# A decoder trunk on eight cores: rotation and head sums of the first mixer as four quadrant products, and one head's copies on VectorE

## The chip, the cores and the metric

The kernel runs on all eight cores of one Trainium2 chip. Each core executes the same program on its own 128 prompt tokens and one sample. The time is the device time of the slowest core in microseconds (us). The engines are named as in the profile: PE is TensorE's matmul, PEld its weight load, DVE is VectorE, ACT is ScalarE, POOL is GpSimd and SP is the queue that starts most loads.

## The reference

Two layers of a decoder in fp32. The first layer (mixer A) attends in three groups of 8 heads with windows and dilations (128, 1), (512, 4) and (2048, 16) and merges the groups by their softmax denominators. The second layer (mixer B) attends over a window of 128. Each layer ends in a convolutional feed-forward net. The change is in the preparation of queries and keys in mixer A and in its attention:

```python
q = rope(rms_norm(qkv[:, :, 0, g], q_g[g]), pos)
k = rope(rms_norm(qkv[:, :, 1, g], k_g[g]), pos)
x1, x2 = xf[..., :half], xf[..., half:]
return jnp.concatenate([x1 * cos - x2 * sin, x2 * cos + x1 * sin], axis=-1).astype(x.dtype)
p, lse = softmax_lse(s)
o = jnp.einsum('nbgrqk,nbkgd->nbqgrd', p.astype(v.dtype), vb)
```

`rms_norm` divides each head's 64 features by the root of their mean square. The kernel does it after the rotation, since the factor is one number per token and head.

## The kernel before

Features lie on the 128 partitions, tokens on the free axis. A chunk of 128 features holds two heads of 64, so mixer A works through four pairs of heads (p = 0 to 3). For each pair, 12 pieces of queries or keys are projected (`PIECES`, line 186; 128, 256 or 260 tokens each). A main product is 8 chunks of the model dimension times three fp32r products of split operands (lines 572 to 574).

What follows a piece is the same each time. ScalarE evicts it twice (kind "ev"): its square to `sq` (line 1092) and its values with the norm's gain to `qg` (line 1093). TensorE then issues the step "aux" (lines 945 to 960): two fp32 products of 128 by 128, one with `rot32`, which swaps the halves of each head with a sign, into PSUM bank ROT, and one with `blk32`, ones in two diagonal blocks, into bank SSQ: the sum of squares of the own head on all of its 64 partitions. `rot32` has nothing outside these two blocks either. ScalarE makes the factor from the sums (kind "rt": Ln, line 1100, then Exp, line 1102), GpSimd multiplies by the cosines (line 1230), VectorE multiplies the rotated values by the sines, adds and scales (lines 1154, 1158, 1166). There are 48 such steps.

A pair is attended to in eight tiles (`TILES`, line 242): four residues of 65 queries, the last one with the sample, times two heads; tile n is residue n // 2, head n % 2. Scores of one tile lie in two PSUM banks (BX, BY; `score_parts`, line 891); each score product contracts the 64 partitions of its head, and the products for two neighbouring tiles, which are of different heads, are issued in turns (lines 999 to 1007). VectorE masks and takes the maximum in two parts (kinds "mx", line 1175, and "sc", line 1184), ScalarE exponentiates ("ex", line 1125), VectorE scales ("sm", line 1208). TensorE turns the shares ("tr", lines 1029 and 1032; for the sample tile also "tz", line 1036), and `probs_out` (line 1061) copies them from PSUM to SBUF: 455 columns (line 1068), a small rest (line 1069), and for the sample tile 195 columns of shares of old keys (line 1071). The values times shares ("pv", line 1057) use 128 rows and 64 columns of the array. The sample's old keys have a product of their own ("zc", line 1015), which waits until the scores in the same bank have been masked.

The order of all this is written out once (`mixer_a_order`, line 246), and every engine goes through the same list and issues what is its own:

```python
for n in range(NPIECE):
    piece_begins(p + 1, n)
    order.extend(values_times_shares(p, n))
    order.extend(turn(p, n - 2))
    order.extend(scores_over(p, n - 1))
    piece_goes_on(p + 1, n, following, scores_both(p, n) + scale(p, n - 1))
```

`turn` is tr, (tz), cp, (cz), where cp and cz are the copies. `scores_over` is sc of its tile, mx of the next one, zc for the sample tile, ex. `piece_goes_on` is aux of the piece before, the next main product, then `scores_both` and sm, and rt. So pair p is attended to while pair p + 1 is projected (`pair_with_next`, line 359). The last pair has no pair behind it (`pair_alone`, line 376); there TensorE issues idle products (`keep_clock`, line 610) between its steps. `values` (line 280) projects the values of two pairs at a time. After mixer A the residual h is loaded by SP (line 1354) and the A output is projected (`aout_pe`, line 1363).

Of the kernel before, what the change touches and what calls it, by code (L numbers as in the profile page):

```python
# [23 lines left out]
ACT = mybir.ActivationFunctionType  # L24
# [8 lines left out]
HD = 64  # L33
# [378 lines left out]
def build(nc, a, outs):  # L412
    with ExitStack() as ctx:
# [31 lines left out]
        eps = sb("eps", [P, 1])  # L445
# [4 lines left out]
        ps = ctx.enter_context(nc.psum_tensor("ps", [P, 8, 512], F32))  # L450
        ident, ones, blk32, rot32 = [cst[:, P * e:P * e + P] for e in range(4)]
        blk, rot = head_ops[:, 0, :], head_ops[:, 1, :]
        ROT, SSQ, BX, BY, BT, BO = 2, 3, 4, 5, 6, 7
# [311 lines left out]
        def start_pe(pe):  # L765
# [7 lines left out]
        s1_ready, aux_done, rot_read, ln_done, r_ready, s1_sum, roped = [  # L773
            sem(f"qk_{x}") for x in ("s1", "aux", "rot_read", "ln", "r", "sum", "roped")]
# [5 lines left out]
        pt_old_out = sem("a_pt_old_out")  # L780
        pt_out, pv_done, o_out, o_hi_ready, o_lo_ready = [
            sem(f"a_{x}") for x in ("pt_out", "pv", "o_out", "o_hi", "o_lo")]
# [3 lines left out]
        sq0, sq1, qg0, qg1, s1a, s1b, s2, rr = carve(temps, *[NQ] * 8)  # L786
        sq, qg = [sq0, sq1], [qg0, qg1]
# [62 lines left out]
        def kq_views(buf, of, i):  # L850

            what, g, where, n = PIECES[i]
            if g == 2 and what == "k":
                return region(buf[:, K2_AT:K2_AT + W], where), shaped(of[:, 0:n], where)
            if what == "q":
                at = Q_AT + NQ * g
            elif where == "own":
                at = K1_OWN if g else K0_AT + P
            else:
                at = {"edge": K0_AT, "mid0": K1_AT, "mid1": K1_AT + 2 * P}[where]  # L860
            return buf[:, at:at + n], of[:, 0:n]
# [47 lines left out]
        def mixer_a_pe(pe):  # L909
# [7 lines left out]
            for step in ORDER:  # L917
                kind, p = step[0], step[1] if len(step) > 1 else None
                if kind in ("main", "v"):
# [4 lines left out]
                    for k in range(KC):  # L924
                        if kind == "main":
                            u = kq_unit(p, i)
                            wait_first(u)
                            where, n = PIECES[i][2:]
                            mm = product(pe, shaped(ps[:, job % 2, 0:n], where), [x[:, k, :] for x in w_parts(u, P)],
                                         [region(x[:, k, :], where) for x in (xh_a, xl_a)], k == 0, k == KC - 1)  # L930
# [6 lines left out]
                        elif p == 0:  # L937

                            wait_normed(pe, z_left if g and tile < 4 else z_right, k)
                        mm = product(pe, ps[:, job % 2, 0:VW], [value_columns(hi, k, i) for hi in (True, False)],  # L940
                                     [x[:, k % 4, :] for x in w_parts(u, VW)], k == 0, k == KC - 1)
# [3 lines left out]
                elif kind == "aux":  # L945
                    t = NPIECE * p + step[2]
                    n = PIECES[step[2]][3]
# [7 lines left out]
                    if step[2] == 0:  # L955

                        pe.wait_ge(vs_out, 2 if p == 3 else 1)
                    for bank, m, of in ((ROT, rot32, qg), (SSQ, blk32, sq)):
                        mm = pe.matmul(ps[:, bank, 0:n], m, of[t % 2][:, 0:n], start=True, stop=True)  # L959
                    mm.then_inc(aux_done, 1)  # L960
                elif kind == "small":
                    g = step[2]
# [16 lines left out]
                elif kind in ("sx", "ss"):  # L979
                    r, h = step[2:]  # L980
# [27 lines left out]
                elif kind == "zc":  # L1008
                    r, h = step[2:]
# [51 lines left out]
        def probs_out(eng, copy, step, done):  # L1061

            kind, p, r, h = step
            eng.wait_ge(turned, TURNED.index(step) + 1 + (kind == "tr" and r == SAMPLE_TILE))
            if p:
                eng.wait_ge(pv_done, tile_count(p - 1, r) + 1)
            if kind == "tr":
                copy(pt[:, r, :, h, :], ps[:, BT, 0:7 * NR].rearrange("p (b c) -> p b c", b=7))
                copy(pt_small[:, r, h, :], ps[0:12, BO, SMALL_AT:OLD_AT]).then_inc(done, 1)
            else:  # L1070
                copy(pt_old[:, :, h, :], ps[:, BO, OLD_AT:OLD_AT + 3 * NR].rearrange("p (b c) -> p b c", b=3)).then_inc(done, 1)

        def mixer_a_act(act):
            for step in ORDER:
                kind, p = step[0], step[1] if len(step) > 1 else None
                if kind == "w":
                    split_w_hi(act, p)
                    copy_cache(act, p - 6)
                elif kind == "left_mm":
                    norm_rsqrt(act, z_left)  # L1080
                elif kind == "left":
                    norm_hi(act, z_left, p)
                elif kind == "ev" and p == "kq":
                    p, i = step[2:]
                    t, job, n = NPIECE * p + i, job_no("main", p, i), PIECES[i][3]
                    act.wait_ge(proj_full, job + 1)
                    if t >= 2:

                        act.wait_ge(aux_done, t - 1)
                        act.wait_ge(s1_ready, t - 1)  # L1090
                    g = PIECES[i][1] + (3 if PIECES[i][0] == "k" else 0)
                    act.activation(sq[t % 2][:, 0:n], ps[:, job % 2, 0:n], ACT.Square)
                    act.activation(qg[t % 2][:, 0:n], ps[:, job % 2, 0:n], ACT.Copy, scale=head_g[:, g:g + 1]) \  # L1093
                        .then_inc(proj_out, 1)
                elif kind == "rt":
                    t, n = NPIECE * p + step[2], PIECES[step[2]][3]
                    act.wait_ge(aux_done, t + 1)
                    if t:
                        act.wait_ge(roped, t)
                    act.activation(rr[:, 0:n], ps[:, SSQ, 0:n], ACT.Ln, bias=eps[:], scale=1.0 / HD).then_inc(ln_done, 1)  # L1100
                    act.wait_ge(ln_done, t + 1)
                    act.activation(rr[:, 0:n], rr[:, 0:n], ACT.Exp, scale=-0.5).then_inc(r_ready, 1)
                elif kind == "ev":
                    blk, t = step[2:]
                    job, slot = job_no("v", blk, t), VALUES[t][2]
                    act.wait_ge(proj_full, job + 1)
                    if blk and t == 0:

                        act.wait_ge(pv_done, 4 * BLOCK_PAIRS * blk)
                        act.wait_ge(v_stored, 32 * blk)  # L1110
                    act.copy(vals[:, slot, :], ps[:, job % 2, 0:VW]).then_inc(proj_out, 1)
                elif kind == "sev":
                    act.wait_ge(small_done, NG * (p + 1))
                    act.copy(vals[0:12, V_SMALL, :], ps[0:12, ROT, 0:VW]).then_inc(vs_out, 1)
                elif kind == "kc":
                    act.wait_ge(ck_turned, p + 1)
                    if p:
                        act.wait_ge(scored, 10 * p)
                    act.copy(kc[:].rearrange("p g c -> p (g c)"), ps[:, BT, 0:NG * P]).then_inc(ck_out, 1)
                elif kind == "ex":  # L1120
                    r, h = step[2:]
                    slot, last = tile_no(p, r, h) % 2, r == 3
                    act.wait_ge(masked, scores_no("zc" if last else "sc", p, r, h) + 1)
                    m = low[0:NR, slot, 1 + last:2 + last]
                    act.activation(s_all[:, slot, :], s_all[:, slot, :], ACT.Exp, bias=m, scale=-1.0,
                                   accum_out=low[0:NR, slot, 3:4]).then_inc(exped, 1)
                    if last:
                        act.activation(s_old[:, h, :], s_old[:, h, :], ACT.Exp, bias=m, scale=-1.0,
                                       accum_out=low[0:NR, slot, 4:5]).then_inc(exped, 1)
                elif kind == "cp":  # L1130
                    probs_out(act, act.copy, ("tr",) + step[1:], pt_out)
                elif kind == "cz":
                    probs_out(act, act.copy, ("tz",) + step[1:], pt_old_out)
                elif kind == "pv":
                    act.wait_ge(pv_done, tile_count(p, step[2]) + 1)
                    act.copy(o_a[:, p, :].rearrange("p (j r) -> p r j", r=4)[:, RES[step[2]], :], ps[:, BO, 0:NR]) \
                        .then_inc(o_out, 1)
                elif kind == "os":
                    act.wait_ge(proj_full, len(PRODUCTS))
                    act.wait_ge(o_out, 4 * (p + 1))  # L1140
                    act.copy(o_hi[:, p, :], o_a[:, p, :]).then_inc(o_hi_ready, 1)

        def mixer_a_dve(v):
            v.wait_ge(masks_in, 16)
            v.wait_ge(rope_in, 16)
            for step in ORDER:
# [3 lines left out]
                elif kind == "rt":  # L1150
# [13 lines left out]
                        v.wait_ge(k_stored[p % 2], 16 * NG * (p // 2))  # L1164
                    to, of = kq_views(kq[p % 2], x, step[2])
                    v.tensor_tensor(to, of, kq_views(kq[p % 2], rr[:, 0:n], step[2])[1], ALU.mult).then_inc(roped, 1)  # L1166
                elif kind == "mx":
                    r, h = step[2:]
                    no = tile_no(p, r, h)
# [985 lines left out]
```

## Time and profile before

| What | Value |
|---|---|
| Median of 3 runs | 920.36 us (919.6 to 920.43) |
| The profiled execution | 925.24 us |
| Its span, slowest core (0) | 923.4 us |
| Spans of the eight cores | 899.8 to 923.4 us |
| PE busy | 849.1 us (92%) |
| DVE busy | 442.4 us (48%) |
| ACT busy | 401.1 us (43%) |
| POOL busy | 132.8 us (14%) |
| Line 959 (rotation and head sums), PE | 50.8 us, 192 records |
| Chain that ended last, PE's share | 83% |

The share of busy time is an average over stages with different limits, so what the change is worth is read from its own stage. Matmuls are pipelined, and their ends are modelled by the profiler; what a product costs in a row of products is the distance of the starts. PEclk is the granted TensorE clock as a share of 2.4 GHz.

### The profile page before, as it was taken

The numbers are of one execution on the slowest core, as the hardware profiler recorded it, in microseconds if no ns is written. First come the engines' busy times: TensorE is split into PE (matmuls) and PEld (weight loads), VectorE is DVE, ScalarE is ACT, GpSimd is POOL, SyncE is SP. The second block draws the span as 40 slices with busy tenths as digits, with TensorE's granted clock in tenths as the row PEclk, the third lists the DMA queues.
The fourth block names the chain that finished last, engine by engine and source line by source line (L and its number), as shares of the span: only waits on it lengthen the run. The fifth ranks groups of instructions, "written<-read, shape, count | busy, mean of one in ns | idle before, by whom it ended". The sixth has DMA issues, their size and how long they took to land.

```text
span 923.4 us, 18255 instructions; the slowest of 8 cores (899.8 to 923.4 us)
## 1 busy us (share of the span) xinstructions
PE 849.1 (92%) x7297; PEld 794.5 (86%) x7297; DVE 442.4 (48%) x1114; ACT 401.1 (43%) x973; POOL 132.8 (14%) x99
## 2 busy tenths in 40 slices
PE   0479989999999999999867999999999899999998
PEld 0379989898898899987766999999999766999998
DVE  2850034554555200655627688888534645344410
ACT  3541235565566202664435666665423534233300
POOL 1640134321333202230020000000000000000000
PEclk9989989999999999999857999999999958999999
DMA  8421174431433602530035455566657920688830
GB/s 237 123 85 55 33 174 130 131 101 36 132 102 91 141 2 70 149 104 15 2 122 178 126 181 184 179 181 207 206 157 227 320 99 1 208 283 297 290 100 16
DMA packets 41342, 126.39 MB, mean 137 GB/s; under 512 B 5495, under 2 KB 12945, under 8 KB 39754
## 3 DMA queue, kind: packets, MB, share of 16 engines
q1 hardware_dynamic: 39626, 113.56, 39.9%
q10 hardware_dynamic: 1536, 11.13, 4.6%
q8 instruction: 59, 0.97, 0.4%
q0 software_dynamic: 96, 0.52, 0.4%
q14 instruction: 25, 0.20, 0.1%
HBM read 121.16 MB, written 15.69 MB: 148 GB/s over the span
## 4 chain that ended last, share of the span: by engine, by line
PE 83%; DMA 4%; DVE 4%; ACT 3%; issue 2%; POOL 2%; SPq 1%; ACTq 0%; DVEq 0%; POOLq 0%
PE ps L572 15%; PE ps L573 15%; PE ps L574 15%; PE ps L1431 9%; PE ps L959 4%; PE ps L1455 4%; DMA w_raw<-in_weights 3%; PE ps L1732 2%; PE ps L1057 2%; PE ps L614 2%; PE ps L1699 2%; PE ps L1001 2%; PE ps L1005 2%; PE ps L1763 2%; PE ps L1029 2%
## 5 line engine op out<-in xcount | busy, mean ns | idle before, releaser
L572 PE MATMUL ps<-xh,w_hi 128*128 128x260 f32 (+3 forms) x720 | 213.6, 297 | 4.5 <-ACT arena L1093 4.3
L573 PE MATMUL ps<-xl,w_hi 128*128 128x260 f32 (+3 forms) x720 | 205.7, 286 | 0.0
L574 PE MATMUL ps<-xh,w_lo 128*128 128x260 f32 (+3 forms) x720 | 205.6, 286 | 0.0
L572 PEld LDWEIGHTS ps<-xh,w_hi 128*128 128x128 f32 x720 | 138.0, 192 | 6.8 <-ACT arena L1093 5.6
L573 PEld LDWEIGHTS ps<-xl,w_hi 128*128 128x128 f32 x720 | 138.1, 192 | 1.0
L574 PEld LDWEIGHTS ps<-xh,w_lo 128*128 128x128 f32 x720 | 137.9, 191 | 0.0
L567 POOL TENSOR_TENSOR w_lo<-w_raw,w_hi 128x1024 fp32r<-128x1024 f32 x26 | 65.3, 2516 | 186.1 <-ACT w_hi L563 186.1
L563 ACT CAST w_hi<-w_raw 128x1024 fp32r<-128x1024 f32 x61 | 63.2, 1042 | 33.5 <-DMA w_raw<-in_weights 23.7
L1154 DVE TENSOR_TENSOR arena<-ps,rope 128x260 f32<-128x260 f32 (+2 forms) x48 | 19.7, 410 | 92.1 <-PE ps L959 92.1
L572 PE MATMUL ps<-xh,w_more 128*128 128x260 f32 (+1 forms) x224 | 63.5, 283 | 0.0
L573 PE MATMUL ps<-xl,w_more 128*128 128x260 f32 (+1 forms) x224 | 63.5, 283 | 0.0
L574 PE MATMUL ps<-xh,w_more 128*128 128x260 f32 (+1 forms) x224 | 63.3, 282 | 0.0
L572 PE MATMUL ps<-w_hi,xh 128*128 128x256 f32 x160 | 48.2, 301 | 16.1 <-DVE xl L651 15.2
L1431 PE MATMUL ps<-late_f 128*128 128x132 f32 x544 | 61.7, 276 | 0.0
L1431 PEld LDWEIGHTS ps<-late_f 128*128 128x128 f32 x544 | 61.4, 190 | 0.0
L1536 ACT COPY arena<-ps 128x3 f32<-128x3 f32 x88 | 14.4, 164 | 97.7 <-PE ps L1431 52.6
L1230 POOL TENSOR_TENSOR arena<-arena,rope 128x260 f32<-128x260 f32 (+2 forms) x48 | 38.1, 794 | 99.8 <-DVE kq_odd L1166 44.7
L959 PE MATMUL ps<-arena,cst 128*128 128x260 f32 (+2 forms) x192 | 50.8, 387 | 1.0 <-ACT arena L1100 1.0
L567 DVE TENSOR_TENSOR w_lo<-w_raw,w_hi 128x1024 fp32r<-128x1024 f32 x35 | 44.6, 1275 | 12.7 <-ACT w_hi L563 12.6
L1175 DVE CUSTOM_DVE_ANT_0 arena<-ps,mask_a,top 65x396 f32<-65x396 f32 x32 | 20.0, 624 | 57.7 <-PE ps L1005 48.7
L572 PEld LDWEIGHTS ps<-w_hi,xh 128*128 128x128 f32 x160 | 31.1, 194 | 19.1 <-DVE xl L651 9.2
L1379 DVE TENSOR_TENSOR arena<-arena,ps 128x260 f32<-128x260 f32 (+3 forms) x32 | 11.2, 356 | 73.4 <-PE ps L1455 35.7
(193 smaller groups left out, 1922.3 us busy)
## 6 DMA issues: line engine op xcount, KB each, us to landing
w_raw<-in_weights SPq DMA_DIRECT2D x75, 512.0 KB, 4.5
late_f<-in_weights SPq DMA_DIRECT2D x64, 512.0 KB, 5.6
arena<-in_weights SPq DMA_DIRECT2D x51, 512.0 KB, 4.6
out_cache<-in_cache ACTq DMA_DIRECT2D x23, 356.0 KB, 3.9
arena<-in_x SPq DMA_DIRECT2D x8, 258.0 KB, 11.2
arena<-in_x SPq DMA_DIRECT2D x8, 256.0 KB, 11.9
out_v_a<-arena SPq DMA_DIRECT2D x2, 1024.0 KB
out_cache<-in_cache ACTq DMA_DIRECT2D x7, 292.0 KB, 4.7
```

What stands on the lines that cost most here:

```text
L563: act.copy(ring_hi[a_slot(u)], raw(u)).then_inc(w_hi_ready, 1)
L567: eng.tensor_tensor(ring_lo[a_slot(u)], raw(u), ring_hi[a_slot(u)].bitcast(F32), ALU.subtract).then_inc(w_lo_dve if lo_on_dve(u) else w_lo ...
L572: pe.matmul(out, w[0], x[0], start=first, stop=False)
L573: pe.matmul(out, w[0], x[1], start=False, stop=False)
L574: return pe.matmul(out, w[1], x[0], start=False, stop=last)
L614: pe.matmul(ps[:, bank, 0:2 * P], blk, head_ops[:].rearrange("p a n -> p (a n)"), start=True, stop=True)
L959: mm = pe.matmul(ps[:, bank, 0:n], m, of[t % 2][:, 0:n], start=True, stop=True)
L1154: v.tensor_tensor(shaped(s2[:, 0:n], where), shaped(ps[:, ROT, 0:n], where), region(rope[:, 1, :], where), ALU.mult).then_inc(rot_read, 1)
L1175: v.tensor_tensor_reduce(s[:, 0:SX], ps[0:NR, BX, 0:SX], mask_a[:, S_A * r:S_A * r + SX], scale=-SCALE, scalar=top[0:NR], op0=ALU.add, op1 ...
L1230: pool.tensor_tensor(shaped(s1[t % 2][:, 0:n], where), shaped(qg[t % 2][:, 0:n], where), region(rope[:, 0, :], where), ALU.mult) \
L1431: mm = pe.matmul(ps[:, i % 4, 0:z.n], late_w(u)[:, k, :], z.x[:, k, :], start=k == 0, stop=k == KC - 1)
L1455: mm = pe.matmul(ps[:, 4 + n % 4, 0:z.m], late_w(u)[:, b, :], z.f[:, c, :], start=c == 0, stop=c == FC - 1)
```

## The change

In each aux step, the two products of 128 by 128 become four of 64 by 64: for each head h, its rotation from the rows of the head to the same partitions of bank ROT, and its sum of squares from the same rows to the other head's partitions of bank SSQ. ScalarE's Ln is issued twice, once for each head, and reads the sums at the other head's partitions and writes the factor at the own ones. The copies of turned shares (cp, cz) are issued by ScalarE for head 0 only and by VectorE for head 1.

```diff
-                    for bank, m, of in ((ROT, rot32, qg), (SSQ, blk32, sq)):
-                        mm = pe.matmul(ps[:, bank, 0:n], m, of[t % 2][:, 0:n], start=True, stop=True)
+                    for h in range(2):
+                        own, other = [slice(HD * e, HD * e + HD) for e in (h, 1 - h)]
+                        pe.matmul(ps[own, ROT, 0:n], rot32[own, own], qg[t % 2][own, 0:n], start=True, stop=True)
+                        mm = pe.matmul(ps[other, SSQ, 0:n], blk32[own, own], sq[t % 2][own, 0:n], start=True, stop=True)
                     mm.then_inc(aux_done, 1)
...
-                    act.activation(rr[:, 0:n], ps[:, SSQ, 0:n], ACT.Ln, bias=eps[:], scale=1.0 / HD).then_inc(ln_done, 1)
+                    for h in range(2):
+                        own, other = [slice(HD * e, HD * e + HD) for e in (h, 1 - h)]
+                        ins = act.activation(rr[own, 0:n], ps[other, SSQ, 0:n], ACT.Ln, bias=eps[own], scale=1.0 / HD)
+                    ins.then_inc(ln_done, 1)
...
-                elif kind == "cp":
+                elif kind == "cp" and step[3] == 0:
                     probs_out(act, act.copy, ("tr",) + step[1:], pt_out)
-                elif kind == "cz":
+                elif kind == "cz" and step[3] == 0:
                     probs_out(act, act.copy, ("tz",) + step[1:], pt_old_out)
...
+                elif kind == "cp" and step[3] == 1:
+                    probs_out(v, v.tensor_copy, ("tr",) + step[1:], pt_out)
+                elif kind == "cz" and step[3] == 1:
+                    probs_out(v, v.tensor_copy, ("tz",) + step[1:], pt_old_out)
```

The last four lines stand in VectorE's pass over the order (`mixer_a_dve`), behind its "rt". The order itself is unchanged.

## Rows read from the trace of the kernel before

**Rows 1.** Busy time by stage (us), instructions in brackets, granted clock, DMA share, GB/s.

```profile
core 0: us, PE busy (x) PEld busy (x) DVE busy (x) ACT busy (x) POOL busy (x), PEclk, DMA share, GB/s
178.00:238.00 60.00, 59.33 (x590) 53.78 (x588) 31.81 (x84) 34.87 (x88) 15.73 (x13) 1.00 0.28 83
430.00:456.00 26.00, 21.57 (x266) 17.98 (x265) 15.44 (x44) 11.47 (x29) 0.00 (x0) 1.00 0.01 2
456.00:478.00 22.00, 14.93 (x128) 12.38 (x127) 7.37 (x17) 8.16 (x21) 4.81 (x2) 0.51 0.16 51
```

**Rows 2.** Waits of TensorE, 178 to 430 us: total, times, longest.

```profile
PE ps L1015 <- DVE low L1184: 0.9, 3, 0.3
```

**Rows 3.** Groups by line and shape: busy us, mean ns, idle time before.

```profile
L959 PE MATMUL ps<-arena,cst 128*128 128x260 f32 x96 | 26.6, 400 | 0.0
...
L1100 ACT ACTIVATE arena<-ps,eps 128x260 f32<-128x260 f32 x24 | 11.1, 464 | 14.7 <-PE ps L959 12.8 <-DVE kq_even L1166 1.8
...
L1791 DVE COPY arena<-ps 128x176 f32<-128x176 f32 x12 | 3.9, 328 | 0.0
```

**Rows 4.** Timeline of TensorE, product to scores to aux: start us, duration us.

```profile
240.81 0.28 PE L573 MATMUL ps<-xl,w_hi 128*128 128x260 f32 x1
240.93 0.28 PE L574 MATMUL ps<-xh,w_lo 128*128 128x260 f32 x1
241.14 0.32 PE L1001 MATMUL ps<-kq_odd 64*65 64x128 f32 x1
241.15 0.43 PE L1005 MATMUL ps<-kq_odd 64*65 64x260 f32 x1
241.30 0.38 PE L1001 MATMUL ps<-kq_odd 64*65 64x128 f32 x2
241.42 0.38 PE L1005 MATMUL ps<-kq_odd 64*65 64x260 f32 x1
...
241.99 0.27 PE L1005 MATMUL ps<-kq_odd 64*65 64x128 f32 x1
242.18 0.71 PE L959 MATMUL ps<-arena,cst 128*128 128x128 f32 x4
...
242.85 0.28 PE L573 MATMUL ps<-xl,w_hi 128*128 128x256 f32 x1
```

**Rows 5.** Timeline of TensorE round three aux steps.

```profile
132.15 1.04 PE L959 MATMUL ps<-arena,cst 128*128 128x260 f32 x4
...
133.14 0.28 PE L573 MATMUL ps<-xl,w_hi 128*128 128x260 f32 x1
...
247.31 1.10 PE L959 MATMUL ps<-arena,cst 128*128 128x260 f32 x4
...
248.36 0.28 PE L573 MATMUL ps<-xl,w_hi 128*128 128x256 f32 x1
...
278.76 1.14 PE L959 MATMUL ps<-arena,cst 128*128 128x260 f32 x4
...
279.86 0.28 PE L573 MATMUL ps<-xl,w_hi 128*128 128x256 f32 x1
```

**Rows 6.** Timeline of all engines at tiles 5 and 6 of a pair.

```profile
277.15 0.75 DVE L1184 CUSTOM_DVE_ANT_0 arena<-ps,mask_a,low 65x512 f32<-65x512 f32 x1 [1.08 <-PE ps L1001]
277.45 0.22 PE L1032 MATMUL ps<-cst,arena 65*12 65x65 f32 x1
277.71 0.54 ACT L1068 COPY arena<-ps 128x455 f32<-128x455 f32 x1 [1.49 <-PE ps L1032]
...
277.83 0.62 DVE L1175 CUSTOM_DVE_ANT_0 arena<-ps,mask_a,top 65x396 f32<-65x396 f32 x1
277.96 0.87 PE L1015 MATMUL ps<-kc,kq_odd 64*65 64x128 f32 x6 [0.29 <-DVE low L1184]
```

**Rows 7.** Timeline of all engines in the last pair, tiles 1 to 3.

```profile
440.52 0.54 ACT L1068 COPY arena<-ps 128x455 f32<-128x455 f32 x1 [1.42 <-PE ps L1032]
...
440.65 0.62 DVE L1175 CUSTOM_DVE_ANT_0 arena<-ps,mask_a,top 65x396 f32<-65x396 f32 x1
...
441.43 0.29 PE L1001 MATMUL ps<-kq_odd 64*65 64x128 f32 x1 [0.18 <-DVE low L1175]
```

## The prediction

> **What bounds the kernel now.** I read the sums by stage first. The change touches mixer A alone, and there from 118 us, where the first query and key pieces begin, to about 478 us. In the stretch 178 to 238 TensorE is busy for 59.33 of 60 us, VectorE for 31.81 and ScalarE for 34.87 [rows 1]; the two other stretches in which a pair of heads is attended to while the next pair is projected read alike. The list of TensorE's waits from 178 to 430 us agrees: its only wait for VectorE is that of the product of the old keys (line 1015) for the masked maximum (line 1184), three times, 0.9 us in all [rows 2]. So TensorE is the bound up to 430 us, and a microsecond taken from its queue there is a microsecond of the kernel, as long as nobody makes it wait. From 430 to 456 us, where the last pair is attended to alone, it is busy for 21.57 of 26 us and a chain of all three engines sets the pace.
>
> **The quadrants.** Each of the 48 aux steps now issues a rotation and a head-sum product of 128 by 128. An fp32 product leaves two records (two passes): 24 steps of 260 columns, two products each, make 96 [rows 3]. A pass of 128 columns takes 0.11 us, one of 260 therefore 0.22, and a step four of them in a row. After the change it is eight passes in four quadrants, two in each, half the time if the four run together. The nearest rows are the scores (lines 1001 and 1005), which use the two row halves of the array alternately. There line 1005 starts at 241.15, 0.01 us after line 1001, and takes 0.27 us to its second pass at 241.42, while line 1001 goes on beside it at 241.30 [rows 4]. So halves run side by side in fp32, and line 1057 does it with column halves: 32 passes of 65 columns. Quadrants combine both; no row shows four together. I take four together, the other end is a rival.
>
> One thing speaks against four together. The trace shows two row halves at once only where they write different PSUM banks, and here the two rotations write one bank from different row halves. The Trainium skill, page "TensorEngine Tiling (Array Packing)", section "Gotcha 1: PSUM Pressure", says that different row tiles cannot access the same PSUM bank simultaneously. If that holds between different partitions of the bank too, two quadrants run at a time; that is the second rival's price.
>
> **What the quadrants cost.** Passing from whole-array products to halves has a price of its own. Into the halves: product to product is 0.12 us (240.81 to 240.93), product to first score 0.21 (240.93 to 241.14), so 0.09 of wait, and the first pass of 128 columns takes 0.16 instead of 0.11 (241.14 to 241.30), 0.05 more. Out of them: 0.19 instead of 0.11 to the first aux pass (241.99 to 242.18), 0.08, and from there to the second main product 0.67, where four passes and one product make 0.56, so 0.11 more [rows 4]. Together 0.14 in and 0.19 out. I take the same 0.33 for quadrants, since a passage between ways of dividing the array is what both have in common; the ends are nothing and twice that.
>
> A new step of 260 columns, from its first pass to the second main product: 0.27 and 0.22 for the passes, 0.02 for four starts, 0.19 out, 0.12 for the first main product, 0.82. Where the step follows turned shares there is also the 0.09 of entry, 0.91 against 1.05 now (247.31 to 248.36): 0.14 saved. Where it follows the old keys' product, TensorE is in halves already: 0.82 against 1.10 (278.76 to 279.86), 0.28 saved. Where it follows a main product: 0.91 against 0.99 (132.15 to 133.14), 0.08 saved [rows 5]. A step of 128 columns: 0.16, 0.11, 0.02, 0.19, 0.12 make 0.60 against 0.67, 0.07 saved [rows 4].
> Count, for each of the last three pairs: six steps after turned shares (0.84), three after old keys or after values times shares (0.84), one short one and two after main products (0.23): 1.9, three times 5.7. Of the three 0.28 I strike one per pair, since the next turn waits for scaled shares of VectorE and finds them no sooner: 0.8 off, 4.9. The first pair has 12 steps after main products, 1.0 at most and nothing at least, since that stretch also waits for weights; I take 0.4. Saved: **5.3 us**.
>
> **What moves to VectorE.** The 16 copies of turned shares of head 1 (and four of old shares) leave ScalarE. Beside the halved Ln this is no gain there: one more Ln per step, 0.46 us each [rows 3], 48 times, at most 22 us, against 16 copies of 0.54 and their small ones. ScalarE has 25 of 60 us free [rows 1], so both are hidden, except at a pair's end, where the next main product waits for Ln, Exp and the eviction behind it; there the shorter step pays for the longer Ln, and I take 0 (bounds 0 and 0.46 for each of three).
> On VectorE a copy of 455 columns lies between 0.33 us (176 columns, line 1791) [rows 3] and 0.75 (512 columns, line 1184) [rows 6]; by columns between the two, 0.68. With the small copy issued behind it the next instruction starts about 0.70 after the first copy's start. VectorE has 28 of 60 us free [rows 1], so its sum hides too. The place does not. The copy stands in the written order ahead of VectorE's next masked maximum (the step sc), which waits for nothing of it. Queued behind the copy's wait for the transposes are sc, mx and, for the sample tile, zc; TensorE waits for all three.
> Two places pay. First, tile 6 of each pair (the sample tile, head 0): TensorE issues the transposes of tile 5 (head 1), then the old keys' product, which waits for sc of tile 6. Today line 1184 starts at 277.15, beside the transposes, and line 1015 at 277.96, 0.81 later. The last transpose starts at 277.45 and its copy at 277.71 [rows 6]. After the change the copy starts at 277.71, sc at 278.41, line 1015 at 279.22: 1.26 later, TensorE idle. Three pairs: 3.8 us. In the other iterations of these stretches a full main product of about 2.9 us (24 times 0.12) stands between the transposes and the next wait, so 1.26 hides.
> Second, the last pair has no products to hide behind. The copy starts at 440.52; today mx (line 1175) starts at 440.65 and the scores that wait for it at 441.43 [rows 7]. After the change sc starts at 441.22, mx 0.68 behind it (as 277.83 is behind 277.15 [rows 6]) at 441.90, the scores 0.78 behind mx, as today, at 442.68: 1.25 later. It happens for tiles 1 and 3, and for tile 5 at the old keys' product: 3.7 us. The tile behind these scores is turned after them on TensorE, so nothing gives it back, and the load of h, the A output and everything later move by as much.
>
> **Sum.** Minus 5.3, plus 3.8, plus 3.7: 2.2 us slower. The profiled execution took 925.24 us (span 923.4, the rest around it), 4.9 above the median of the runs; its difference on the median 920.36 gives **922.6 us**. About 0.2% (1.8 us) is what a measurement of this kernel can tell from no change.
>
> **Rivals.** *Cheap passages, faster.* If going into and out of quadrants costs little, each of 33 long steps in the last three pairs saves up to 0.43: with the first pair 17 us, less 7.5, 911; with half of the passages' price, 917. It decides below about 0.24 us of passage per step. For it: quadrant weights have 64 columns. Against it: every passage the trace has shows its wait [rows 4].
> *Quadrants not together, slower.* Two at a time, a step has four passes again and the passages come on top: about 0.3 for each of 45 steps, 13 us, with 7.5 of stalls 941. The trace shows what is nearest the other way, halves side by side, and line 1001 starting its second pass at 241.30 after line 1005's first, so a waiting pass holds up no other half [rows 4].
> The Trainium skill, page "TensorE: Matmul & The Clock Gate", section "The mechanism", says that matmuls keep program order in start and end; the rows contradict it, since both passes of the first line 1001 come earlier in the program than line 1005.
> In strict order the eight passes would take five slots, 1.09 us for 0.88, and the kernel some 950.
> *The clock falls earlier.* In 430 to 456 the granted clock is 1.00 (2.4 GHz), in 456 to 478 it is 0.51, mostly 1.2 GHz, after TensorE had begun to wait [rows 1]. The change adds three gaps of 1.2 us. If the fall comes some 13 us earlier, half of that stretch, TensorE's 10.8 us of work in it take up to twice as long; the filling products of the clock, up to half of it, stand beside other waits, and of the rest I take most, 4 us more: 926.6.
>
> **How the numbers follow.** Forecast 0.47 (its own range 920 to 926), earlier fall 0.17, cheap passages 0.24, quadrants apart 0.12. The range 914 to 930 leaves out the last case and the far end of the third. Faster by over 0.2%: 0.22 from the third and a little of the first; within 0.2%: 0.2, the low end of the forecast and the high end of the third; slower: the rest, 0.58.
>
> **What would show it.** In the changed trace: aux passes starting four within about 0.05 us and the second four 0.27 later; 0.8 to 0.9 from the first of them to the second main product; line 1015's wait three times near 1.5 us; in the last pair scores 1.2 us later after tiles 1 and 3. It is wrong if the passes start in pairs, if the main product follows the quadrants without the 0.19, or if line 1015 waits as little as now.

## The result and the profile after

The changed kernel took **935.93 us** (median of 10 runs, 934.08 to 939.61), the kernel before 920.24 on the same chip (10 runs, 918.45 to 922.08): a ratio of **1.0174**, 95% interval 1.0157 to 1.0191. That is 15.7 us slower where 2.2 were forecast, and above the range. Runs in which the cores of one die were disturbed are left out of every ratio below; in the table of stages the rows "hidden copies only" and "first pieces whole too" are from such runs, and the four cores of the other die alone give the three stages within 0.2 us of these rows, and 48.3 and 52.4 us for the last pair. The profiled execution of the changed kernel took 934.08 us (span 932.3, on core 4).

The code moved a little: the rotations and head sums of the quadrants are now lines 960 and 961, the two Ln line 1104, the scores 1003 and 1007, the old keys' product 1017, the transposes 1031 and 1034, the copies 1070 and 1071, the masked maxima 1184 (first part) and 1193 (second).

The sums by stage of the changed kernel, core 4, to be held against [rows 1]:

```profile
core 4: us, PE busy (x) PEld busy (x) DVE busy (x) ACT busy (x) POOL busy (x), PEclk, DMA share, GB/s
...
178.00:238.00 60.00, 57.33 (x600) 48.42 (x600) 32.56 (x84) 36.14 (x83) 15.30 (x14) 0.94 0.28 80
...
430.00:456.00 26.00, 20.40 (x211) 16.86 (x212) 14.13 (x39) 10.81 (x26) 0.68 (x1) 0.93 0.02 6
456.00:478.00 22.00, 14.73 (x153) 11.73 (x151) 11.22 (x35) 9.12 (x22) 0.11 (x1) 0.76 0.01 1
```

TensorE is idle for 2.7 of 60 us where it was idle for 0.7, and the granted clock, 1.00 there before, is 0.94. TensorE's timeline on core 0, turned shares to aux step to main product, which answers to [rows 4, 5]:

```profile
248.42 0.22 PE L1034 MATMUL ps<-cst,arena 65*12 65x65 f32 x1
248.57 0.43 PE L960 MATMUL ps<-arena,cst 64*64 64x260 f32 x1
248.58 0.43 PE L961 MATMUL ps<-arena,cst 64*64 64x260 f32 x1
248.58 0.43 PE L960 MATMUL ps<-arena,cst 64*64 64x260 f32 x1
248.59 0.43 PE L961 MATMUL ps<-arena,cst 64*64 64x260 f32 x1
248.84 0.38 PE L960 MATMUL ps<-arena,cst 64*64 64x260 f32 x1
...
249.17 0.39 PE L572 MATMUL ps<-xh,w_hi 128*128 128x260 f32 x1
249.40 0.28 PE L573 MATMUL ps<-xl,w_hi 128*128 128x260 f32 x1
```

The first passes of all four quadrants start within 0.02 us, the second ones 0.27 later, and from the first pass to the second main product it is 0.83 us.

All engines on core 4 at tiles 5 and 6 of a pair, which answers to [rows 6]:

```profile
274.51 0.22 PE L1034 MATMUL ps<-cst,arena 65*12 65x65 f32 x1
274.77 0.63 DVE L1070 COPY arena<-ps 128x455 f32<-128x455 f32 x1 [1.49 <-PE ps L1034]
...
275.45 0.73 DVE L1193 CUSTOM_DVE_ANT_0 arena<-ps,mask_a,low 65x512 f32<-65x512 f32 x1
...
276.12 0.61 DVE L1184 CUSTOM_DVE_ANT_0 arena<-ps,mask_a,top 65x396 f32<-65x396 f32 x1
...
276.24 1.54 PE L1017 MATMUL ps<-kc,kq_odd 64*65 64x128 f32 x6 [1.51 <-DVE low L1193]
```

The copy of head 1 stands ahead of the masked maximum, as its place in the written order says; from the last transpose to the old keys' product it is 1.73 us, before it was 0.51. In the list of TensorE's waits on core 4, 178 to 430 us, this is the first line, 4.5 us where [rows 2] have 0.9:

```profile
PE ps L1017 <- DVE low L1193: 4.5, 3, 1.5
```

What follows the stall was in no term of the sum. Three windows of the same core round it:

```profile
272.00:276.10 4.10, 2.73 (x31) 2.23 (x29) 2.47 (x6) 2.02 (x5) 2.62 (x2) 1.00 0.70 202
276.10:282.90 6.80, 6.66 (x33) 5.56 (x34) 3.70 (x13) 3.75 (x9) 0.44 (x1) 0.50 0.28 80
282.90:290.00 7.10, 7.10 (x85) 5.81 (x85) 1.46 (x5) 2.83 (x8) 0.74 (x1) 1.00 0.00 0
```

TensorE was idle for 1.4 us before 276.1; then the granted clock is 0.50 (1.2 GHz) for 6.8 us, in which TensorE is busy nearly throughout, and 1.00 again behind them. It recurs behind 18 of the 24 stalls (three pairs on eight cores), 14 times for 3.4 us and four times for 6.8; behind the other six the clock stayed at 2.4 GHz. In the kernel before no core shows half clock between 178 and 430.

In the last pair VectorE's queue reads as forecast [rows 7]. The timeline of core 4:

```profile
447.15 0.63 DVE L1070 COPY arena<-ps 128x455 f32<-128x455 f32 x1 [0.47 <-PE ps L1034]
447.83 0.73 DVE L1193 CUSTOM_DVE_ANT_0 arena<-ps,mask_a,low 65x512 f32<-65x512 f32 x1
448.50 0.61 DVE L1184 CUSTOM_DVE_ANT_0 arena<-ps,mask_a,top 65x396 f32<-65x396 f32 x1
...
449.27 0.29 PE L1003 MATMUL ps<-kq_odd 64*65 64x128 f32 x1 [1.39 <-DVE low L1184]
```

The scores start 2.12 us after the copy, before it was 0.91.

**Stages.** For all eight cores I took the starts of the evictions of the pieces (Square on ScalarE, line 1094, before 1092). Stage 0, 1, 2 reaches from the first to the last piece that is projected while pair 0, 1, 2 is attended to; "values" from the last piece of stage 1 to the first of stage 2; "last pair" from the last piece to the last copy of an output. Means over the cores of the profiled executions in us; in brackets the time at half clock in them, where there is any:

| kernel | stage 0 | stage 1 | values | stage 2 | last pair |
|---|---|---|---|---|---|
| before | 62.44 | 62.45 | 61.02 | 64.89 | 49.49 (15.6) |
| changed | 64.19 (3.8) | 64.57 (2.6) | 61.32 (1.7) | 66.22 (3.0) | 57.05 (26.6) |
| quadrants alone (second run) | 61.28 | 61.65 | 61.15 (0.9) | 63.73 | 51.12 (20.6) |
| copies alone (second run) | 64.46 (1.7) | 65.42 (3.8) | 61.01 | 67.47 (3.0) | 56.36 (25.5) |
| copies behind the maxima | 61.27 | 62.46 | 61.23 (1.7) | 63.70 | 52.36 (23.9) |
| stalls filled | 62.51 | 63.33 | 61.73 (2.6) | 65.02 | 52.73 (8.5) |
| no copy ahead of tile 6 | 61.32 | 62.09 | 61.36 (1.7) | 63.70 | 56.23 (25.9) |
| hidden copies only | 61.34 | 63.32 | 61.76 (3.0) | 63.70 | 49.50 (15.4) |
| halved Ln alone | 63.06 | 63.07 | 61.41 (0.9) | 65.47 | 50.34 (15.7) |
| last piece whole | 61.28 | 61.85 | 60.42 | 63.70 | 51.50 (20.8) |
| first pieces whole too | 61.49 | 62.73 | 60.51 (0.4) | 63.91 | 52.41 (22.8) |
| and idle products | 61.49 | 62.83 | 60.41 (0.4) | 64.07 | 52.38 (11.8) |

The mean span of the eight cores goes from 913.0 to 924.5 us between the two profiled executions, 11.5: 5.2 in the three stages, 7.6 in the last pair, 0.3 at the values, and 1.6 less in all the rest. The times of the profiled executions differ by 8.8 (925.24 and 934.08); that of before lay 4.9 above the median of its runs, that of after 1.9 below, and 8.8, 4.9 and 1.9 make the 15.6 between the medians.

### The profile page after: what moved, and what is told of

Same layout as the page of the kernel before. It is cut to its first block, busy times and chain, and to the rows that moved or that the text cites. A ratio compares the mean times of both kernels' runs of the same rounds, so it can differ in the third digit from the quotient of the medians.

```text
span 932.3 us, 18687 instructions; the slowest of 8 cores (916.5 to 932.3 us)
## 1 busy us (share of the span) xinstructions
PE 846.9 (91%) x7489; PEld 775.9 (83%) x7489; DVE 454.8 (49%) x1150; ACT 416.0 (45%) x985; POOL 130.0 (14%) x99
## 4 chain that ended last, share of the span: by engine, by line
PE 44%; DVE 2%; ACT 1%; issue 1%; DMA 1%; POOL 1%; SPq 0%; ACTq 0%; DVEq 0%
PE ps L1440 8%; PE ps L573 7%; PE ps L572 7%; PE ps L574 7%; PE ps L1464 4%; PE ps L1741 2%; PE ps L1708 2%; PE ps L1945 2%; PE ps L1772 2%; PE ps L614 1%; DMA arena<-in_x_own 1%; PE ps L1754 1%; PE ps L1716 1%; POOL w_more L567 1%; PE ps L1727 0%
## 5 line engine op out<-in xcount | busy, mean ns | idle before, releaser
L567 POOL TENSOR_TENSOR w_lo<-w_raw,w_hi 128x1024 fp32r<-128x1024 f32 x26 | 63.4, 2445 | 184.3 <-ACT w_hi L563 184.3
L1440 PEld LDWEIGHTS ps<-late_f 128*128 128x128 f32 x544 | 61.4, 190 | 0.0
L1130 ACT ACTIVATE arena<-arena,low 65x908 f32<-65x908 f32 x32 | 33.7, 1053 | 56.4 <-DVE low L1193 36.4
L1159 DVE TENSOR_TENSOR arena<-ps,rope 128x260 f32<-128x260 f32 (+2 forms) x48 | 19.6, 408 | 78.0 <-PE ps L961 77.9
L1104 ACT ACTIVATE arena<-ps,eps 64x260 f32<-64x260 f32 (+2 forms) x96 | 44.5, 463 | 18.6 <-PE ps L961 16.6
## 6 DMA issues: line engine op xcount, KB each, us to landing
arena<-in_x SPq DMA_DIRECT2D x8, 256.0 KB, 12.1
```

The source lines that it names most:

```text
L567: eng.tensor_tensor(ring_lo[a_slot(u)], raw(u), ring_hi[a_slot(u)].bitcast(F32), ALU.subtract).then_inc(w_lo_dve if lo_on_dve(u) else w_lo ...
L1104: ins = act.activation(rr[own, 0:n], ps[other, SSQ, 0:n], ACT.Ln, bias=eps[own], scale=1.0 / HD)
L1159: v.tensor_tensor(shaped(s2[:, 0:n], where), shaped(ps[:, ROT, 0:n], where), region(rope[:, 1, :], where), ALU.mult).then_inc(rot_read, 1)
L1440: mm = pe.matmul(ps[:, i % 4, 0:z.n], late_w(u)[:, k, :], z.x[:, k, :], start=k == 0, stop=k == KC - 1)
```

## The experiments

My theory after the result, S: the quadrants do what was forecast; the copies on VectorE make the loss, by the stalls and by the half clock behind them. The rivals, Q in each expectation, differ from run to run. The four chips on which these kernels ran differ by up to 1.2% for the kernel before, so ratios are to the kernel before on the same chip, and the table above is read for the stages.

**Either part alone.** The quadrants alone: all copies stay on ScalarE.

```diff
-                elif kind == "cp" and step[3] == 0:
+                elif kind == "cp":
                     probs_out(act, act.copy, ("tr",) + step[1:], pt_out)
...
-                elif kind == "cp" and step[3] == 1:
-                    probs_out(v, v.tensor_copy, ("tr",) + step[1:], pt_out)
```

> Quadrants and the halved Ln stay, all copies of turned shares go back to ScalarE. Theory S (the copies stand ahead of the masked maximum on VectorE, TensorE idles, and behind that idle time the clock falls): no stall before line 1017 beyond 0.5 us, no low clock at 200 to 210, 275 to 285 and 400 to 412 us, and the 5.3 us of the forecast for the quadrants, 914 to 917. Rival Q (quadrant steps themselves give the array less to do, so the clock falls on their account): the low stretches stay and the time is 924 to 930.

> The quadrants alone once more (all copies on ScalarE), for an interval on the whole time. Theory S: at full clock they save 4.7 us, and some 3 of these go back where the clock falls at the values and in the last pair, so that 1 to 3 us stay: ratio 0.9965 to 0.999. Rival Q: they give back all or more, ratio 1.000 to 1.004.

Measured: 920.83 and 923.25 us the first time, beside a median of 920.37 before; the second time a ratio of 0.9998 (0.9978 to 1.0018), which lies between S and Q. The eight cores' mean span was 911.2 us, the kernel before's 912.9 (medians over the runs): 1.7 us won on the mean core, nothing on the slowest.

The copies alone: the kernel before with the branches for head 1 on VectorE.

```diff
-                elif kind == "cp":
+                elif kind == "cp" and step[3] == 0:
                     probs_out(act, act.copy, ("tr",) + step[1:], pt_out)
...
+                elif kind == "cp" and step[3] == 1:
+                    probs_out(v, v.tensor_copy, ("tr",) + step[1:], pt_out)
```

> The products are whole again, as before the change, with one Ln; only the copies of head 1 are on VectorE. Theory S: the stalls (7.5 us) and the clock that falls behind them, some 13 us in the changed kernel, without the quadrants' gain: 936 to 943, with low clock behind the old keys' product in the pairs. Rival Q: only the stalls, 927 to 929, and no low clock before 440 us.

> The copies of head 1 on VectorE alone once more, with the steps of before, for an interval on the whole time. Theory S: they make the whole loss and a little more than it, ratio 1.013 to 1.020. Rival Q: a part of the loss, a third or more, belongs to the two changes together; ratio 1.011 or less.

Measured: 935.05 and 935.92 us, then a ratio of 1.0130 (1.0099 to 1.0162), 12.0 us, at the edge of S. The mean span is 926.7 us, 13.8 above before. The stall is the changed kernel's, in TensorE's waits on core 3 of the second run:

```profile
PE ps L1015 <- DVE low L1188: 4.5, 3, 1.5
```

On the mean core 13.8 less 1.7 make 12.1, beside the 11.5 of the changed kernel (one execution of either kernel); on the slowest core 12.0 and 0 leave about 3.7 of its 15.7, which these runs don't assign (its own runs were on another chip).

**The copy two instructions later.** VectorE issues the copy behind the two masked maxima; tile 7, which has none behind it, stays.

```diff
-                    probs_out(v, v.tensor_copy, ("tr",) + step[1:], pt_out)
+                    behind_mx.append(step)
+                    if step[2] == SAMPLE_TILE:
+                        copy_behind()
...
                 elif kind == "mx":
...
+                    copy_behind()
```

> As the changed kernel, but VectorE issues its copy of the turned shares behind the masked maxima sc and mx instead of ahead of them (tile 7 as it was). Theory S: both stalls go, the clock stays up in the pairs, and ScalarE is rid of the copies: 911 to 916, about 22 us below the changed kernel. Rival Q: the stalls go (7.5 us) and the falls stay: 926 to 930.

Measured: ratio 1.0025 (0.9949 to 1.0102), 921.76 to 927.26 us. The list of waits on core 4 has the wait for line 1193 back at the size of before:

```profile
PE ps L1017 <- DVE low L1202: 0.9, 3, 0.3
```

No core shows half clock in the stages, and stages 0 and 2 are those of the quadrants alone. So in these stages not the copies' time on VectorE but their place costs. The last pair takes 51.4 us on seven cores, 51.12 with the quadrants alone; core 4 took 58.9, at half clock for 44. The time itself fell between S and Q.

**The stalls filled.** The stalls stay, and TensorE passes idle products in them: 12 ahead of the old keys' product, and in the last pair 18 in place of 6 behind head 1.

```diff
+                    if h == 0:
+                        done = NPIECE * (p + 1) + 6 if p < PAIRS - 1 else NPIECE * PAIRS
+                        pe.wait_ge(rot_read, done)
+                        keep_clock(pe, ROT, 12)
...
-                        keep_clock(pe, 0, IDLE_FIRST if kind == "sx" else IDLE_TILE)
+                        keep_clock(pe, 0, IDLE_FIRST if kind == "sx" else IDLE_TILE + 12 * step[3])
```

> As the changed kernel with its stalls, but TensorE fills them: 12 idle products of 256 columns before the old keys' product of head 0, and 12 more before the scores behind a tile of head 1 in the last pair. It does nothing for the stalls themselves. Theory S: the clock no longer falls in the pairs and falls later in the last pair, so the time is near the sum of the forecast, 921 to 926. Rival Q: the idle products do not help, 934 to 938.

Measured: ratio 1.0071 (1.0015 to 1.0127), 924.49 to 930.88 us, between the two again. The windows of core 4 for stages 0 and 1:

```profile
178.00:238.00 60.00, 58.80 (x643) 49.96 (x643) 33.52 (x87) 37.14 (x86) 17.05 (x15) 1.00 0.28 81
242.00:303.00 61.00, 59.55 (x657) 50.16 (x655) 37.05 (x92) 40.93 (x91) 22.43 (x16) 1.00 0.41 112
```

The clock stays at 1.00 on every core in the three stages, and stage 0 takes 62.51 us: 1.23 over the quadrants alone, which is the bare stall, and 1.68 under the changed kernel, which is the half clock. The cores of the changed kernel say the same: core 2, whose clock did not fall in stage 0, took 62.51 us there, the five cores with 3.4 us at half clock 63.97 to 64.03, the two with 6.8 us 65.48 and 65.52. The last pair, whose order on VectorE is that of the change, takes 52.73 us with 8.5 at half clock, 4.3 less than the changed kernel's 57.05 with 26.6.

**Where the copy must not stand.** In stages 0 to 2 the one copy ahead of tile 6 goes back to ScalarE; the last pair is the changed kernel's. Then the same with the last pair's copies on ScalarE too.

```diff
-                elif kind == "cp" and step[3] == 1:
+                elif kind == "cp" and step[3] == 1 and (p == PAIRS - 1 or step[2] != 2):
```
```diff
-                elif kind == "cp" and step[3] == 1:
+                elif kind == "cp" and step[3] == 1 and p < PAIRS - 1 and step[2] != 2:
...
-                elif kind == "cz" and step[3] == 1:
+                elif kind == "cz" and step[3] == 1 and p < PAIRS - 1:
```

These two expectations, and the two behind them, give stages between the starts of the exponentials that end the pieces (59.8, 60.1 and 56.4 us for the quadrants alone, medians over the cores), not between evictions.

> The change with one copy of each of the first three pairs back on ScalarE: that of tile 5, which stands on VectorE's queue ahead of the reductions of tile 6. The last pair is as in the change. Theory S: that one copy makes both the stall ahead of the old keys' product and the half clock behind it; pairs 0 to 2 take 59.8, 60.1, 56.4 us (within 0.4) with no half clock, the last pair stays at about 52 us, and the time is 925 to 930 us. Rival Q: the stall goes but the half clock comes from VectorE's other copies or from the quadrants; pairs 0 to 2 take 61 to 62 us with 3.4 us or more at half clock, and the time is 931 to 935 us.

> As the run before, and the last pair's copies back on ScalarE too, so that VectorE copies tiles 1, 3 and 7 of the first three pairs only. Theory S: these are hidden, so all stretches and the time are those of the quadrants alone, 920.5 to 924 us; the difference from the run before, 4 to 7 us, is the last pair's. Rival Q: copies on VectorE cost wherever they are, 926 us or more.

Measured: 1.0095 (1.0057 to 1.0132) and 1.0030 (0.9989 to 1.0072); by exponentials 59.8, 60.4, 56.4 and 59.8, 61.4, 56.4 us. With three of four copies on VectorE stages 0 and 2 have neither stall nor half clock: S. The last pair takes 56.23 with its copies on VectorE and 49.50 without, 6.7 us: S. Stage 1 of the second kernel is longer than S says, and its timeline shows why, on core 5:

```profile
296.22 1.05 ACT L563 CAST w_hi<-w_raw 128x1024 fp32r<-128x1024 f32 x1 [2.91 <-DMA w_raw<-in_weights]
...
297.96 0.39 PE L572 MATMUL ps<-w_hi,xh 128*128 128x256 f32 x1 [2.49 <-ACT arena L1095]
```

At the end of stage 1 ScalarE waits for a transfer of weights, and the eviction queued behind that split holds TensorE for 2.49 us. What the stage wins earlier is in part lost there.

**The second Ln.** The kernel before with its Ln in two halves.

```diff
-                    act.activation(rr[:, 0:n], ps[:, SSQ, 0:n], ACT.Ln, bias=eps[:], scale=1.0 / HD).then_inc(ln_done, 1)
+                    for h in range(2):
+                        own = slice(HD * h, HD * h + HD)
+                        ins = act.activation(rr[own, 0:n], ps[own, SSQ, 0:n], ACT.Ln, bias=eps[own], scale=1.0 / HD)
+                    ins.then_inc(ln_done, 1)
```

> The kernel before with its one Ln of 128 partitions replaced by two of 64 partitions, and nothing else. Theory S: inside the pairs the second Ln is hidden (pairs 0 to 2 stay at 61.7, 61.8, 57.6 us), at the three pair ends it lies on the path: 7.5 becomes 8.0 us, and the stretch with the values grows from 65.1 by 0.4 to 2.0 us, by the larger if the clock falls there; the time is 921.5 to 924 us. Rival Q: hidden everywhere, 919.5 to 921 us with all stretches as before.

Measured: 928.60 and 934.58 us beside a median of 929.86, too few to say anything of the whole; the stages say it: 0.62, 0.62 and 0.58 us more. The 8.0 us between pairs came out as S has it, but it is no cost: the second Ln moves the exponential that I had measured from, and by the evictions nothing changes between the pairs. The cost is inside the stages, where S had none. TensorE's waits for ScalarE, 178 to 430 us on core 0, of this kernel and then of the kernel before:

```profile
PE ps L959 <- ACT arena L1102: 1.9, 2, 1.1
PE ps L572 <- ACT arena L1114: 1.9, 1, 1.9
PE ps L572 <- ACT arena L1093: 1.0, 1, 1.0
```
```profile
PE ps L572 <- ACT arena L1111: 1.3, 1, 1.3
PE ps L959 <- ACT arena L1100: 1.0, 2, 0.7
...
PE ps L572 <- ACT arena L1093: 0.4, 1, 0.4
```

4.8 us for 2.7: where stages 0 and 1, the values and the last pair begin TensorE waited for ScalarE's chain already, and the second Ln lengthens it. The same waits with the quadrants alone (second run, core 5) are as long:

```profile
PE ps L960 <- ACT arena L1104: 2.1, 2, 1.2
PE ps L572 <- ACT arena L1116: 1.8, 1, 1.8
PE ps L572 <- ACT arena L1095: 0.9, 1, 0.9
```

**One Ln where it counts.** The quadrants alone, but with whole-array products and one Ln for the last piece of each pair; then for the first two pieces of pairs 1 to 3 as well (the edit shown, less ScalarE's Ln, which branches in the same way); then with the 18 idle products in the last pair.

```diff
+        def whole(step):
+            return step[2] == NPIECE - 1 or step[1] and step[2] < 2
...
+                    if whole(step):
+                        for bank, m, of in ((ROT, rot32, qg), (SSQ, blk32, sq)):
+                            mm = pe.matmul(ps[:, bank, 0:n], m, of[t % 2][:, 0:n], start=True, stop=True)
```

> The quadrants alone (all copies on ScalarE), but the last piece of each pair keeps the two whole-array products and the one Ln. Theory S: what the quadrants win in the pairs is partly given back at the pair ends, where the second Ln lies on the chain from the last piece's products to the next pair's first product; the stretches between pairs go back from 8.0 to 7.5 us, the stretch with the values from 67.1 to 65.1 with no half clock in it, pairs 0 to 2 stay within 0.2 us of the quadrants alone (59.8, 60.1, 56.4), and the time is 914 to 919 us, below the kernel before. Rival Q: the pair ends don't matter, because another chain ends there; the stretches between pairs stay at 8.0, the values' at 67.1, and the time is that of the quadrants alone, 920.5 to 923.5 us.

> The run with the last piece whole, and pieces 0 and 1 of pairs 1 to 3 whole as well (one Ln each). Times between starts of the evictions of the pieces (Square on ScalarE). Theory S: ScalarE has no free time at a pair's first pieces (shares of the exponentials, Ln, weight split, evictions without a gap), so the second Ln of pieces 0 and 1 makes the first product behind them wait 0.9 us for an eviction; with one Ln there that wait goes, a pair takes 60.7 to 60.9 us (before 62.44, quadrants alone 61.27) and the third of them 63.1 to 63.3; the ratio to the kernel before is 0.994 to 0.997. Rival Q: the two steps lose in the array what ScalarE wins, the pair stays at 61.2 to 61.4, ratio 0.997 to 0.999.

> The run before, and in the last pair 12 more idle products behind each score step of head 1 (18 for 6). Theory S: the time that the last pair loses at half clock (about 20 us of it, of 50) is won back in part: from the last eviction of a piece to the last output copy 47 to 49 us for 50 to 51.5, 8 us or less at half clock; ratio 0.990 to 0.995. Rival Q: the idle products themselves stand in the way of the scores, and what they give back they take; 50 to 52 us, ratio that of the run before.

Measured: 0.9973 (0.9951 to 0.9995), 0.9957 (0.9911 to 1.0003) and 0.9999 (0.9974 to 1.0024). With the last piece whole the three stages stay within 0.2 us of the quadrants alone and the values' stretch has no half clock on any core (the quadrants alone had it on six cores in their first run, on two in the second), the gaps between pairs are 0.2 us shorter by the evictions, and the kernel is, just measurably, faster than before. By the exponentials the stretches between pairs stayed at 8.0 us, where S had 7.5, and the values' fell from 67.1 to 65.5, where S had 65.1. With the first pieces whole, theory S failed: the evictions of pieces 1 to 4 of stage 0 follow each other by 6.97, 4.16 and 6.12 us on the mean core, with the quadrants alone by 7.48, 4.54 and 5.02, and the stage is 0.2 us longer. TensorE's wait for ScalarE at the start of stage 0 (core 6) is 0.4 us before, 0.9 with the quadrants alone, 0.4 with the last piece whole and 0.4 with the first pieces whole too. So one Ln for the last piece had already taken away what there was to win at this place, and the two further whole-array steps cost 0.2 us in the array: that is Q's mechanism, though the stage lies above Q's range. The idle products cut the last pair's half clock from 22.8 to 11.8 us and not its time (52.41 and 52.38): Q.

## Why the prediction was wrong

**The quadrants: right in form, 1.4 us too large.** They run four together and their passages cost what was forecast: 0.83 us to the second main product for 0.82. The rival that they run apart is out: the two row halves write one bank, at different partitions, and start within 0.02 us. The Trainium skill, page "TensorEngine Tiling (Array Packing)", section "Gotcha 1: PSUM Pressure", keeps different row tiles from one bank at the same time; for different partitions of it this trace does not agree, and the measurement decides. The Trainium skill, page "TensorE: Matmul & The Clock Gate", section "The mechanism", says that matmuls keep program order in start and end. Taken pass by pass this trace does not agree either: the first quadrant's second pass starts at 248.84, behind the fourth's first at 248.59. The four products as wholes do start in program order, and the scores in [rows 4], which the prediction held against the page, can be read so too. The stages 0 to 2 win 1.2, 0.8 and 1.2 us (quadrants alone, second run), the gaps between pairs 0.2 twice, the values' stretch 0.2 (on its six cores without half clock there), the first pair 0.1 to 0.3 (an estimate, as its length differs by 5 us between the cores of one execution): some 3.9 for 5.3. The work in TensorE's queue shrank by more than was counted: over the pieces of pair 1 (from 2.5 us ahead of their first eviction to 2.5 us ahead of pair 2's) TensorE's busy time falls by 2.1 us, where 1.9 were counted for a pair. Core 6 before, and with the quadrants alone (second run):

```profile
161.01:230.16 69.15, 68.47 (x675) 62.31 (x674) 36.37 (x94) 39.20 (x96) 19.91 (x16) 1.00 0.30 87
165.34:233.16 67.82, 66.38 (x723) 56.42 (x722) 37.09 (x94) 45.78 (x108) 18.87 (x16) 1.00 0.32 90
```

But its idle time rises from 0.68 to 1.44 us: by 0.25 for the next turn, which the forecast had struck off, and by 0.5 for ScalarE, which it had not. What is missing is thus the second Ln, 0.6 us a stage by itself. "Both are hidden, except at a pair's end" rested on ScalarE's idle share of a whole stage, and the list of TensorE's waits was read for VectorE alone; its lines for ScalarE showed where no time was free.

**The copies: the stalls right, the sum wrong.** The copy takes 0.63 us (0.68 forecast), the next instruction starts 0.68 after it (0.70); the stall is 1.22 more per pair (1.26). Three make 3.7 for 3.8. For the last pair the waits of TensorE from 430 to 480 us on core 4 are these; the rows of the same waits before stand below them:

```profile
PE ps L1003 <- DVE low L1184: 4.3, 6, 1.4
...
PE ps L1017 <- DVE low L1193: 1.5, 1, 1.5
```
```profile
PE ps L1001 <- DVE low L1175: 1.8, 6, 0.7
...
PE ps L1015 <- DVE low L1184: 0.3, 1, 0.3
```

Together 3.7 more, as forecast.

**The step that failed** is the price of a stall. The sum took it as idle time alone; the clock stood among the rivals, and there in the last pair alone. In stages 0 to 2 the clock falls behind the stall: 3.8, 2.6 and 3.0 us at half clock per core on the mean. Against the kernel with filled stalls that costs 1.7, 1.2 and 1.2 us, 4.1 in all. In the last pair 11.0 us more go at half clock, and of its 7.6 us more 3.7 are the stalls; the other 3.9 are a remainder that I put down to the clock. Two readings come near it: the kernel with filled stalls is 4.3 us shorter there, and between two cores of the changed kernel (6 and 0) 18.0 us more at half clock go with 4.8 us more, by which 11.0 make 2.9 (an estimate). The rival had 4, and I had given it 0.17. That the size agrees is in part luck: of the 3.9 the quadrants alone show 1.6 (51.12 against 49.49, with 5.0 us more at half clock), without any gap from the copies. At like half clock their last pair is no longer than before (50.61 us with 19.6 on core 1; 50.58 with 19.7 on core 5 before), so these 1.6 go with the clock too; why more of it is at half clock there stays open.

So for the mean core: 2.2 forecast, 1.4 for the quadrants' smaller gain, 4.1 and 3.9 for the clock, 0.5 at the values (0.3 more where 0.2 less was due) and 0.5 for the weights at the end of stage 1 (with filled stalls it is 1.7 over the quadrants alone, where stage 0 is 1.2 over) make 12.6; 11.5 were measured, and what lies outside these stretches came out some 1.2 us shorter (what precedes the pieces, the first pair and all that follows mixer A). The slowest core lost more, 15.7 by the medians; which core ends last, and at what distance from the mean, differs from run to run, and how much of the 4 us between the two is the change's own stays open.

The sign was right. "Cheap passages" and "quadrants apart" are out by the timeline.

## What to carry to other kernels

Where TensorE bounds a stage at full clock, price a new stall twice: its length, and the work behind it that goes at half clock; here a stall of 1.2 us cost 2.4 to 2.9 on the mean core. Before an operation moves to another engine, look at the order of that engine's queue and not only at its free time: the same copies, issued two instructions later, brought neither stall nor half clock in the three stages. An engine's idle share of a stage says nothing of the place; the list of the bounding engine's waits does, if every releaser in it is read.

## What the runs showed of the hardware

A gap of 1.5 us, with TensorE busy nearly throughout on both sides of it, was followed by 3.4 to 6.8 us at 1.2 GHz in 18 of 24 cases, and 12 idle products in that gap kept 2.4 GHz on all eight cores. In the last pair idle products gave the clock back (22.8 to 11.8 us) and not the time where the copies were on ScalarE; where the copies made stalls, they gave back both (26.6 to 8.5 us, and 4.3 us of time). The likely reason, which was not tested, is that they stand in the queue ahead of the scores and cost nothing only where TensorE waits anyway. Four fp32 products of 64 by 64 in four quadrants run together, two of them into each of two banks.
